# Attention values with the values as the loaded operand and two heads' turned probabilities as the moving one

### Which function is being tuned?

```python
_, sel = lax.top_k(score, topk)                      # 256 keys per query, from the index scores
s = jnp.einsum('bqhgd,bqkhd->bqhgk', qg, k_sel) * (HEAD_DIM ** -0.5)     # 8 heads of 64, 2 of keys/values
s = jnp.where(valid[:, :, None, None, :], s, -jnp.inf)
p = jax.nn.softmax(s, axis=-1)
o = jnp.einsum('bqhgk,bqkhd->bqhgd', p, v_sel)       # attention output, 512 wide
...
mix = jnp.concatenate([attn_out, ssd_out], axis=-1) @ w_out
x = x + g1 * rmsnorm(mix, post_mix_g)
...
# experts: per token 8 heads x 16 rows of u and as many of v, each 1024 wide
u_sel = jnp.take(u, eidx, axis=0)
act = gelu(jnp.einsum('thkd,td->thk', u_sel, xb)) * g
v_sel = jnp.take(v, eidx, axis=0)
f = jnp.einsum('thk,thkd->td', act, v_sel)
```

### Which lines change?

The heads are taken in the order 0, 2, 1, 3, 4, 6, 5, 7, so that two neighbours in it share one head of values and the same half of the partitions in the output. For such a pair the values of a key tile (128 keys x 64) are loaded and the turned probabilities of both heads, 256 columns, move. The output thus comes out turned, 64 partitions per head, and needs no turn ahead of the projection; only the other half of the mix is turned, beside the last head. The sums lie along partitions of queries and must now lie along columns: VectorE multiplies identities by the reciprocals, TensorE spreads these with a matrix of ones, VectorE copies the result and multiplies the output by it. The projection takes the other half of the mix first. The turned probabilities have a place for each head of a pair, in columns where the index scores and the mask lay, and the mask lies where the turned probabilities did. In the plan's estimates the attention stage has other durations.

```diff
+HEAD_ORDER = (0, 2, 1, 3, 4, 6, 5, 7)
...
-            (116, select, select, 0), (144, 8 * (wide + 0.2) + 2, 10 + 7 * nb, 7 + 7 * nb), (162, 9, 56, 40),
+            (116, select, select, 0), (144, 8 * (wide + 0.2) + 4, 12 + 6 * nb, 6 + 5.5 * nb), (162, 9, 52, 38),
...
-        AM = T[:, 2048:3072]
+        AM = spread = T[:, 5120:6144]
         RL = [T[:, 3072:4096], T[:, 4096:5120]]
-        PT = grid(T[:, 5120:6144], NB)
+        PT = grid(T[:, 1024:3072], 2)
...
# ScalarE
-                for h in range(HEADS):
-                    yield 118 + 3 * h
-                    smax.wait(act, b, h + 1)
-                    sc.activation(RL[h % 2][:, 0:nk], RL[h % 2][:, 0:nk], ACT.Exp, bias=negmax[:, h:h + 1],
+                for i, h in enumerate(HEAD_ORDER):
+                    yield 118 + 3 * i
+                    smax.wait(act, b, i + 1)
+                    sc.activation(RL[i % 2][:, 0:nk], RL[i % 2][:, 0:nk], ACT.Exp, bias=negmax[:, h:h + 1],
                                   accum_out=psums[:, h:h + 1]).then_inc(sexp.sem, 1)
-                    av.wait(act, b, h)
-                    for i, (lo, hi) in enumerate(turns(nb)):
-                        if i:
-                            yield 119 + 3 * h
-                        ptps.wait(act, b, len(turns(nb)) * h + i + 1)
-                        sc.copy(PT.rearrange("p a n -> p (a n)")[:, lo * P:hi * P], PB[:, 0:(hi - lo) * P])\
-                            .then_inc(ptc.sem, 1)
+                    av.wait(act, b, i // 2)
+                    for turn, (lo, hi) in enumerate(turns(nb)):
+                        if turn:
+                            yield 119 + 3 * i
+                        ptps.wait(act, b, len(turns(nb)) * i + turn + 1)
+                        sc.copy(PT[:, i % 2, lo * P:hi * P], PB[:, 0:(hi - lo) * P]).then_inc(ptc.sem, 1)
+                yield 141
+                mixps.wait(act, b, 1)
+                sc.copy(T[:, 512:1024], bank(5)).then_inc(mixTr.sem, 1)
...
-                yield 145
-                mixps.wait(act, b, 1)
-                sc.copy(mixT.rearrange("p a n -> p (a n)"), TURNED).then_inc(mixTr.sem, 1)
...
# TensorE
-                def turn_probs(h, i):
-
-                    ptc.wait(pe, b, len(cuts) * h + i)
-                    lo, hi = cuts[i]
-                    turn(PB, RL[h % 2][:, lo * P:hi * P], hi - lo).then_inc(ptps.sem, 1)
-
-                def values(h):
-                    ptc.wait(pe, b, len(cuts) * (h + 1))
+                def turn_probs(i, part):
+
+                    ptc.wait(pe, b, len(cuts) * i + part)
+                    lo, hi = cuts[part]
+                    turn(PB, RL[i % 2][:, lo * P:hi * P], hi - lo).then_inc(ptps.sem, 1)
+
+                def values(pair):
+
+
+                    h = HEAD_ORDER[2 * pair]
+                    outs = (TOP, LOW_HALF)[h % 2]
+                    cols = slice(h // 2 * P, (h // 2 + 2) * P)
+                    ptc.wait(pe, b, len(cuts) * (2 * pair + 2))
                     for j in range(nb):
-                        last = te.matmul(OB[:, h * HD:(h + 1) * HD], PT[:, j, :],
-                                         vv[:, j, h // 4 * HD:(h // 4 + 1) * HD], start=(j == 0), stop=(j == nb - 1))
+                        if pair == 3 and j == nb // 2:
+                            rspread.wait(pe, b, 1)
+                            for e, half in enumerate((TOP, LOW_HALF)):
+                                last = te.matmul(PB[half, :], ones[:, 0:HD], spread[:, e * 512:(e + 1) * 512],
+                                                 start=True, stop=True)
+                            last.then_inc(av.sem, 1)
+                        last = te.matmul(OB[outs, cols], vv[:, j, h // 4 * HD:(h // 4 + 1) * HD],
+                                         PT[:, :, j * P:(j + 1) * P], start=(j == 0), stop=(j == nb - 1))
                     last.then_inc(av.sem, 1)
 
                 yield 110
                 scores(0)
                 yield 117
                 dot.wait(pe, b - 1, rows_by(PLANS[b - 1], nb, 1 if nb > NARROW else 0))
-                for h in range(HEADS):
-                    if h < HEADS - 1:
-                        yield 117 + 3 * h
-                        scores(h + 1)
-                    yield 118 + 3 * h
-                    sexp.wait(pe, b, h + 1)
-                    turn_probs(h, 0)
+                for i in range(HEADS):
+                    yield 117 + 3 * i
+                    if i < HEADS - 1:
+                        scores(i + 1)
+                    else:
+                        sread.wait(pe, b, HEADS)
+                        turn(bank(5), mix[:, 512:1024], 4).then_inc(mixps.sem, 1)
+                    yield 118 + 3 * i
+                    sexp.wait(pe, b, i + 1)
+                    turn_probs(i, 0)
                     if len(cuts) > 1:
-                        turn_probs(h, 1)
-                    yield 119 + 3 * h
-                    values(h)
+                        turn_probs(i, 1)
+                    if i % 2:
+                        yield 119 + 3 * i
+                        values(i // 2)
                 yield 144
-                mixr.wait(pe, b, 1)
-                turn(TURNED, mix, KC).then_inc(mixps.sem, 1)
+                mixTr.wait(pe, b, 1)
+                pe.wait_ge(s_wout, 16)
                 for j in range(2):
-                    if j == 0:
-                        yield 145.4
-                        mixTr.wait(pe, b, 1)
-                        pe.wait_ge(s_wout, 16)
-                    for k in range(KC):
-                        yield 145.5 + (j * KC + k) * 0.27
+                    for n, k in enumerate((4, 5, 6, 7, 0, 1, 2, 3)):
+                        yield 144.5 + (j * KC + n) * 0.3
+                        if j == 0 and k == 0:
+                            mixr.wait(pe, b, 1)
                         last = te.matmul(SB[:, j * 512:(j + 1) * 512], mixT[:, k, :],
-                                         w_out_sb[:, k, j * 512:(j + 1) * 512], start=(k == 0), stop=(k == KC - 1))
+                                         w_out_sb[:, k, j * 512:(j + 1) * 512], start=(n == 0), stop=(n == KC - 1))
...
# VectorE
+                yield 140
+                sexp.wait(vec, b, HEADS)
+                steps(ve.reciprocal(rsums, psums))
+                for e in range(2):
+                    last = ve.tensor_tensor(grid(spread[:, e * 512:(e + 1) * 512], 4), over_first(ident, 4),
+                                            over_last(rsums.rearrange("p (k e) -> p e k", e=2)[:, e, :], P), ALU.mult)
+                last.then_inc(rspread.sem, 1)
+                yield 142
+                av.wait(vec, b, 4)
+                steps(ve.tensor_copy(spread[:, 0:512], PB))
                 yield 143
-                av.wait(vec, b, HEADS)
-                steps(ve.reciprocal(rsums, psums))
-                ve.tensor_tensor(grid(mix[:, 0:512], HEADS), grid(OB, HEADS), over_last(rsums, HD), ALU.mult)\
-                    .then_inc(mixr.sem, 1)
+                av.wait(vec, b, 5)
+                ve.tensor_tensor(T[:, 0:512], OB, spread[:, 0:512], ALU.mult).then_inc(mixr.sem, 1)
```

More of the change, by code:

```diff
@@ L523, in hybrid_block @@
         ptc = sig("probsT_ready", TURNS)
-        av = sig("av_psum", HEADS, 1, 1)
+        av = sig("av_psum", HEADS // 2 + 1, 1, 1)
+        rspread = sig("sums_spread", 1, 1)
         mixr = sig("mix_ready", 1, 1, 1)
@@ L618, in index_banks, with score_banks @@
             return (SB if h % 2 == 0 else TB)[:, 0:nb * P]
+        def score_banks(nb, i):
+            return SB[:, 0:nb * P]
         def landed(kind, b, n):
@@ L1382, in mixing, with scores @@
                     last.then_inc(logit.sem, 1)
[L1384 to L1387, removed]
+                def scores(i):
+                    h = HEAD_ORDER[i]
+                    if i == 0 and nb > SHORT:
                         relu.wait(pe, b, HEADS)
+                    sread.wait(pe, b, i)
                     half = slice(h // 4 * HD, h // 4 * HD + HD)
                     for part in wide_steps:
-                        last = te.matmul(SB[:, part], qT[half, h % 4, :], kT[half, part], start=True, stop=True)
+                        last = te.matmul(score_banks(nb, i)[:, part], qT[half, h % 4, :], kT[half, part],
+                                         start=True, stop=True)
@@ new lines, in values @@
+                def values(pair):
[3 more added lines that the diff above has]
+                    ptc.wait(pe, b, len(cuts) * (2 * pair + 2))
+                    for j in range(nb):
+                        if pair == 3 and j == nb // 2:
+                            rspread.wait(pe, b, 1)
+                            for e, half in enumerate((TOP, LOW_HALF)):
+                                last = te.matmul(PB[half, :], ones[:, 0:HD], spread[:, e * 512:(e + 1) * 512],
+                                                 start=True, stop=True)
+                            last.then_inc(av.sem, 1)
```

(20 more changed lines are left out.)

### What does the profiler show before the change?

The page is one execution under the profiler, slowest core; times in us unless marked ns, Lnnn a source line. Parts: engine busy times, 40 slices in busy tenths (PEclk is TensorE's granted clock), DMA queues, the critical chain, the costliest instruction groups (busy, mean ns, idle before and its releaser), DMA issues.

```text
span 3480.3 us, 38470 instructions
## 1 busy us (share of the span) xinstructions
PE 2352.6 (68%) x13284; PEld 1124.3 (32%) x13284; DVE 2439.3 (70%) x5311; ACT 790.9 (23%) x1924; POOL 2120.3 (61%) x2146
## 2 busy tenths in 40 slices
PE   7989964856685667656874667565865668555556
PEld 3756641412241224221431234121532235211111
DVE  1631676677877897779877986889787987844441
ACT  1311212212221222122322232231322222211111
POOL 1000066676767676667666766677766766677775
PEclk9999986797778787888689777988688867977888
DMA  7442089899989998999999999899899998899998
GB/s 285 133 158 70 37 321 393 321 392 357 409 331 402 376 405 313 380 366 374 336 344 376 366 370 324 343 362 392 313 359 362 364 334 300 340 406 409 410 409 330
DMA packets 328269, 1163.51 MB, mean 334 GB/s; under 512 B 38022, under 2 KB 46214, under 8 KB 326154
## 3 DMA queue, kind: packets, MB, share of 16 engines
q0 software_dynamic: 299008, 1088.06, 81.9%
q1 hardware_dynamic: 29066, 72.98, 5.8%
HBM read 1147.54 MB, written 13.37 MB: 334 GB/s over the span
## 4 chain that ended last, share of the span: by engine, by line
PE 33%; DVE 21%; DMA 16%; POOL 15%; issue 10%; ACT 4%; DVEq 0%; ACTq 0%; POOLq 0%
POOL ring L806 14%; DMA ring<-in_peer_v,idxv 7%; DMA ring<-in_peer_u,idxu 7%; PE ps L1476 7%; DVE ring L1745 6%; PE ps L1283 5%; PE ps L1405 3%; DVE W L1940 3%; PE ps L1391 3%; PE ps L1124 3%; PE ps L1446 3%; PE ps L1434 3%; DVE mx L1937 2%; PE ps L1292 1%; ACT W L1032 1%
## 5 line engine op out<-in xcount | busy, mean ns | idle before, releaser
L1476 PE MATMUL ps<-ring,diags 64*64 64x512 f32 x8192 | 1200.2, 714 | 881.3 <-DMA ring<-in_peer_v,idxv 690.1
L806 POOL DMA_INDIRECT ring<-in_peer_u,idxu x1024 | 1066.1, 1041 | 473.6 <-issue 264.7
L806 POOL DMA_INDIRECT ring<-in_peer_v,idxv x1024 | 1022.7, 999 | 393.6 <-issue 260.8
L1745 DVE CUSTOM_DVE_ANT_0 ring<-ring,ps 128x1024 f32<-128x1024 f32 x733 | 879.5, 1215 | 391.0 <-DMA ring<-in_peer_u,idxu 375.6
L1476 PEld LDWEIGHTS ps<-ring,diags 64*64 64x64 f32 x8192 | 343.6, 154 | 1681.6 <-issue 1368.1
L1104 ACT ACTIVATE diags<-ident,wgt 128x64 f32<-128x64 f32 x1024 | 284.4, 337 | 723.2 <-PE ps L1476 714.6
L1745 DVE CUSTOM_DVE_ANT_0 ring<-ring,HX 128x1024 f32<-128x1024 f32 x291 | 348.2, 1221 | 34.2 <-DMA ring<-in_peer_u,idxu 33.4
L1283 PE MATMUL ps<-W,ring 128*128 128x512 f32 (+4 forms) x640 | 212.1, 487 | 11.2 <-ACT ring L872 11.2
L1937 DVE MAX8 mx<-W 128x8 f32<-128x384 f32 (+5 forms) x192 | 171.4, 893 | 4.1
L1940 DVE MATCH_REPLACE8 W<-mx,W 128x384 f32<-128x384 f32 (+5 forms) x192 | 168.2, 876 | 0.0
L768 POOL DMA_DIRECT2D HX<-in_x x7 | 3.7, 531 | 250.1 <-DVE HX L1611 250.1
(11 more groups left out here) (382 smaller groups left out, 2333.1 us busy)
## 6 DMA issues: line engine op xcount, KB each, us to landing
ring<-in_w_ada SPq DMA_DIRECT2D x32, 512.0 KB, 4.2
ring<-in_peer_u,idxu POOLq DMA_INDIRECT x1024
ring<-in_peer_v,idxv POOLq DMA_INDIRECT x1024
spill<-ring SPq DMA_DIRECT2D x7, 1280.0 KB, 4.5
ring<-in_w_ada SPq DMA_DIRECT2D x8, 1024.0 KB, 5.6
W<-spill SPq DMA_DIRECT2D x14, 512.0 KB, 5.3
W<-in_w_in SPq DMA_DIRECT2D x3, 2048.0 KB, 14.9
HX<-in_x POOLq DMA_DIRECT2D x9, 512.0 KB, 4.6
```

What stands on the lines that cost most here:

```text
L806: pool.indirect_dma_start(out=buf, out_offset=None, in_=table[0], in_offset=bass.IndirectOffsetOnAxis(ap=index[:, n:n + 1], axis=0)).then_ ...
L1476: last = te.matmul(dst[outs, cols], diag[(n + m) % GR][half, :], bufs[m][half, cols], start=(n == 0), stop=(n == SLOTS - 2))
L1745: ve.tensor_tensor_reduce(buf, buf, h2c if which is None else TB, 1.0, 0.0, ALU.mult, ALU.add, dots[:, n:n + 1]).then_inc(dot.sem, 1)
```

### How long did it take before?

| | |
|---|---|
| median of 3 runs | 3477.05 us (3473.46 to 3478.59) |
| profiled execution | 3482.04 us, span 3480.3 us |
| TensorE matmul busy | 2352.6 us (68%) |
| VectorE busy | 2439.3 us (70%) |
| GpSimd busy | 2120.3 us (61%) |
| ScalarE busy | 790.9 us (23%) |
| moved by DMA | 1163.51 MB, 334 GB/s over the span |
| mean granted TensorE clock | 0.826 |

### What was predicted before the run?

TensorE, at a granted clock of 0.50, was taken to set attention's pace while gathers starve. Of at most 57 us missing DMA time about a third, 20 us, was counted on, with nothing else per stage: 3457 us, range 3430 to 3485.

### Faster or slower?

The kernel now needs 0.87% less time.

The changed kernel takes 3447.0 us (median of four runs, 3441.53 to 3449.27) against 3476.61 us for the kernel before (median of four): a ratio of 0.9913, 95% interval 0.9896 to 0.9931, faster by some 30 us. The span of the profiled execution is 3445.1 us. All ratios here are of fast runs alone, which matters for one number: of four runs of the change with the plan's old estimates (experiment 1) one took 5185.4 us against 3403.6 to 3417.6 us for the others, and its median of 3412.9 us counts all four.

The account below looks back on a forecast made before the run.

Parts of the forecast that it names:

- the values work itself hardly gets shorter: Values matmuls of attention, a pair of heads: about 7.4 us against 7.36 now; at full clock 3.9 against 4.04 us.
- What a head takes at full clock: Attention, eight key tiles: some 6.3 us a head instead of 10.95, with the stage then bound by DMA.
- The ceiling from the missing DMA time: Attention: 17% of 75 us, 13 us, is missing DMA share; scaled by tiles, seven stages hold 57 us at most.
- the 20 us counted on: Attention stages: about a third of the 57 us is gained, as the clock rises only in part.
- room for rows of v: Plan, beside attention: the new plan leaves room for rows of v, given among the reasons the clock may move; no separate size.
- Nothing per stage: Attention: the dropped turn and copy are replaced by two spreading matmuls and about 2.5 us of VectorE work; net nothing.
- The way to the other side: Attention: clock stays 0.50, plan asks too short an attention, some 2 us VectorE per stage added: 3490 us; slower 0.18.
- VectorE as the next limit: Attention: VectorE comes next as a limit, a reason to count on only about a third, 20 us.

Follow-up runs that it names:

- experiment 1: The changed kernel with the plan's old estimates for attention and projection, against the kernel before: 3412.9 us, ratio 0.9807.

### Why was the prediction right, and which of its steps were not?

**The main cause.** The change is faster because the new form of the values matmuls keeps TensorE's clock up in attention. With everything else of the change in place and only the values matmuls back in their old form (turned probabilities loaded, 64 columns of values moved), the kernel took 3513.9 us, ratio 1.0096 to the kernel before, against 3447.0 us, ratio 0.9913, with the new form: 1.83%, about 64 us. In the attention of the last mixer block that swap moves the granted clock from 0.57 to 0.78, and the scores, which are the same instructions in both, from a mean of 960 to 618 ns. That it is the clock and not the form's own cost was tried the other way round: the kernel before with matmuls added that serve nothing, 139.7 us of TensorE busy time, rose in clock from 0.56 to 0.60 in attention to 0.72 to 0.95 and took 3481.2 us, no more than 0.35% longer. The values matmuls in it, unchanged, fell from 125.5 to 82.6 us busy. The Trainium skill says in "TensorE: Matmul & The Clock Gate", Part 1, that "the default state is throttled, and activity releases the throttle". By that rule the added streams should raise the clock, and the trace agrees, by the clocks just given. Why the old form, in which the recorded matmuls fill 9.6 of every 11 us, leaves the clock at 0.50 is not settled: more columns moved, fewer loaded and an output on half the partitions came together here.

**The size, 3457 us forecast and 3447.0 measured, is partly luck.** It is the sum of three terms, by the ratios: the form takes about 64 us off, the rest of the change about 13, and the plan's new estimates, in the kernel before, put about 47 on. The prediction had 20 us for the first, nothing for the second and no cost for the third. With the plan's estimates left as they were, the changed kernel took 3412.9 us, below the forecast range of 3430 to 3485 us.

**That the values work itself hardly gets shorter** held. The prediction gave 3.9 us for a pair of heads at full clock and eight tiles against 4.04 us in the old form; measured are 3.67 us.

**What a head takes at full clock,** 6.3 us by the prediction, held as well. Where the clock was up nearly all along (0.90 granted, 2820.1 to 2836.8 us of the span), two heads took 16.7 us, start of scores to start of scores, with a pair of slots of v and its wait, 4.6 us, among them: 6.1 us a head without these. The DMA share in that stretch is 0.95, near the bound by DMA that the prediction expected there. In the other three pairs the clock was low in part, so the mean of that attention is 0.78.

**The ceiling from the missing DMA time** held in size, by two errors that offset each other. The prediction took 13 us for the last block from a window of 75 us, which leaves out the first 40 us of the attention and takes in some 14 us of the output projection, and scaled it by tiles to 57 us at most for seven attentions. The whole attention of the last block misses 18.1 us (100.3 us at a share of 0.82), and the shorter ones miss less than their tiles would give: 57.7 us with three to eight tiles, and 7.4 us more with two. The change brought the 57.7 to 36.9 us. These 20.8 us match the 20 us counted on, though again as the rest of large terms: with the old form of the values it is 84.7 us, with the plan as it was and everything else of the change 20.5 us. The kernel gained 30 us, and where the further 9 us come from is not shown.

**The plan was mis-sized, and with the wrong sign.** The prediction took the new estimates for a help, as room for rows of v (matmuls on TensorE) that raise the clock. They cost about half of what the rest of the change gained. With the estimates of before, the changed kernel's ratio was 0.9807, by the ratios 37 us less than with the new ones; and the kernel before, given the new ones, took 3530.5 us, ratio 1.0134. Two parts of it were measured. The lower estimate for the projection stage costs about 22 us: with it put back alone the kernel took 3426.1 us. The lower TensorE estimate in attention costs about 17 us: alone, with all else of the plan as before, it doubles the gathers of v beside attention from 26 to 52, and the kernel took 3427.4 us against 3412.9. A pair of slots of v took TensorE 3.46 us in the timeline after. In the last block these matmuls have 14.3 us of busy time with the new plan and 7.6 with the old one. They lift the clock, in the kernel before to 0.60 to 0.72, but don't earn what they take. That the 17 us are just this TensorE time is not shown: of the 6.4 us by which the last attention grew with the doubled gathers of v, about half lie ahead of its first matmul. The gathers that the plan took away from the projection (258 against 279 in the seven blocks) went to selection and to the stages behind the projection, where the DMA share is 1.00 and 0.92 to 0.99 anyway. The missing DMA time between projection and expert keys was 12.4 us with the old plan and 20.4 us with the new one, and a further 13 us went missing before the first projection. Where exactly the projection estimate loses its 22 us is read from these sums and not tried by itself.

**"Nothing per stage" for the order of heads, the spread division and the turn that falls away** was too careful. With the old form of the values and the new plan, these parts take the time from a ratio of 1.0134 to 1.0096, about 13 us less; the two intervals overlap in part (1.0115 to 1.0154 and 1.0072 to 1.012), so the size is rough.

**The way to the other side** was a clock that stays at 0.50 and a plan that asks for too short an attention, 3490 us. The run with the old form and the new plan is close to that case: its attentions have a clock of 0.57 to 0.74, and it took 3513.9 us, 24 us more than this rival was priced at. It was the new form that kept it away.

**VectorE as the next limit** is seen in part. In the attention of the last block it is busy for 65.8 of 86.0 us, and TensorE for 60.5. TensorE is idle for the first 11 us, in which VectorE ends the selection and makes the mask, and its scores then wait 1.3 us for VectorE's first maximum. Behind that its waits, some 13 us, are for ScalarE: copies, exponentials and the diagonals for the rows of v.

### What carries over to other kernels?

Where TensorE bounds a stage at a granted clock of 0.50 in spite of a high busy share, compare forms of the same product by what they do to the clock, not only by their own time: here two forms of nearly equal length (4.04 and 3.67 us a pair at full clock) differed by 64 us in the kernel, much of it in their neighbours. A schedule that is made from estimates of stages has to be tried apart from the change that it comes with, in both kernels. A faster stage is worth something only if the plan leaves it the transfers that it has now room for, and work of another kind that uses the same engine is not room.

### What did the runs show of the hardware that was not expected?

- A stage in which recorded matmuls and turns fill 9.6 of 11 us, with idle times of about 0.7 and 1.1 us in a head, was held at a granted clock of 0.50 in the last block. All seven attentions of the kernel before average 0.56 to 0.60 with their rims. Busy time by the profile did not tell the clock here.
- 139.7 us of added matmuls cost the kernel at most 12 us (upper end of the interval, 0.35% of 3477 us), with a higher clock that shortened the others. In the last block most of the added streams themselves ran at the low level (3.78 us for four), and it was the turns and the values behind them that ran faster (0.66 and 2.61 us instead of 1.12 and 3.68).
- The loads got shorter too, a median of 137 ns for 64 columns of values against 333 ns for 128 columns of probabilities, at different clocks; the shortest are 132 and 186 ns. The Trainium skill, "TensorE: Matmul & The Clock Gate", Part 2, says that a load's time goes with the number of columns; the shortest ones agree in direction, if not in proportion.
